# Fox's sums over the values by pairs of heads: values as the loaded operand, probabilities streamed

## What was changed

For a pair of heads the values (128 tokens x 64 channels) are loaded and 128 columns of transposed probabilities are streamed. The even head writes partitions 0 to 63 of the bank, the odd one 64 to 127, in turn, block by block of keys. The result stands by channel and needs no transposes. The denominator and the gate, by token, are multiplied first, and this product is transposed in place of the gated output, copied out by ScalarE, and multiplied in at the end. The transposed probabilities have a set of buffers for each head of a pair, and the pair's sums stand where those of its odd head stood; the even head's place is empty.

```diff
-            def fox_head(h):
-                pe.wait_ge(s_p0, h + 1)
-                pe.wait_ge(s_p1, h + 1)
...
-                at, cols = slice(h % 4 * FOX_D, (h % 4 + 1) * FOX_D), slice(h * FOX_D, (h + 1) * FOX_D)
+            def fox_pair(p):
+
+                pe.wait_ge(s_p0, 2 * p + 2)
+                pe.wait_ge(s_p1, 2 * p + 2)
...
+                if p == 2:
+                    pe.wait_ge(s_gTs, 1)
+                bank, at = (pV, pO)[p // 2], slice(p * P, (p + 1) * P)
                 for j in range(NB):
-                    last = mm((pV, pO)[h // 4][:, at], probsT[:, j, :], vals[:, j, cols], start=(j == 0), stop=(j == NB - 1))
+                    for i in range(2):
+                        cols = slice((2 * p + i) * FOX_D, (2 * p + i + 1) * FOX_D)
+                        last = mm(bank[i * FOX_D:(i + 1) * FOX_D, at], vals[:, j, cols], probsT[i][j // 4][:, j % 4, :],
+                                  start=(j == 0), stop=(j == NB - 1))
                 last.then_inc(s_av, 1)
...
-            def fox_y_transposes(r):
-                pe.wait_ge(s_fo, 3 * r + 3)
-                if r:
-                    pe.wait_ge(s_yl, 3)
+            def fox_gate_transposes(r):
+
+                pe.wait_ge(s_fo, 3 * r + 2)
+                pe.wait_ge(*((s_yr, 1), (s_fo, 3))[r])
                 for i in (2 * r, 2 * r + 1):
-                    last = tp(pV[:, i * P:(i + 1) * P], fox_o[:, i * P:(i + 1) * P], ident)
+                    last = tp((pO, pV)[r][:, i * P:(i + 1) * P], fox_o[:, i * P:(i + 1) * P], ident)
                 last.then_inc(s_yt, 1)
...
-                     29: [lambda: fox_y_transposes(0)], 38: [lambda: fox_y_transposes(1)]}
+                     22: [lambda: fox_gate_transposes(0)], 33: [lambda: fox_gate_transposes(1)]}
...
-                extra.setdefault((*SCORES_AT, i + 4)[h + 1] + 1, []).append(lambda h=h: fox_head(h))
+                if h % 2:
+                    extra.setdefault((*SCORES_AT, i + 4)[h + 1] + 1, []).append(lambda p=h // 2: fox_pair(p))
...
+            def fox_gate_out(r):
+                act.wait_ge(s_yt, r + 2)
+                af(foxT[:, 2 * r:2 * r + 2, :].rearrange("p e t -> p (e t)"), (pO, pV)[r][:, 2 * P * r:2 * P * (r + 1)], ACT.Copy)\
+                    .then_inc(s_gTs, 1)
...
-                if i == 30:
-                    y_out((s_yt, 2), yh[1][:, 0:2, :], pV[:, 0:2 * P])
-                if i == 38:
-                    y_out((s_yt, 3), yh[1][:, 2:4, :], pV[:, 2 * P:])
+                if i in (23, 33):
+                    fox_gate_out(i // 33)
+                if i in (25, 35):
+                    r = i // 35
+                    y_out((s_fo, 3 * r + 3), yh[1][:, 2 * r:2 * r + 2, :], fox_g[:, 2 * P * r:2 * P * (r + 1)])
...
-            def fox_out(r):
+            def fox_gate(r):
...
-                dve.wait_ge(s_av, 4 * r + 4)
-                v.tensor_tensor(fox_o[:, cols].rearrange("p (h d) -> p h d", d=FOX_D), (pV, pO)[r][:, 0:2 * P].rearrange(
-                    "p (h d) -> p h d", d=FOX_D), bc(fox_den[:, heads], FOX_D), ALU.mult).then_inc(s_fo, 1)
-                dve.wait_ge(s_fo, 3 * r + 2)
-                stt(fox_o[:, cols], fox_o[:, cols], 0.5, fox_g[:, cols], ALU.mult, ALU.mult).then_inc(s_fo, 1)
+                stt(fox_o[:, cols].rearrange("p (h d) -> p h d", d=FOX_D), fox_g[:, cols].rearrange("p (h d) -> p h d", d=FOX_D),
+                    0.5, bc(fox_den[:, heads], FOX_D), ALU.mult, ALU.mult).then_inc(s_fo, 1)
+
+            def fox_out(r):
+
+                cols = slice(2 * P * r, 2 * P * r + 2 * P)
+                dve.wait_ge(s_av, 2 * r + 2)
+                dve.wait_ge(s_gTs, r + 1)
+                v.tensor_tensor(fox_g[:, cols], (pV, pO)[r][:, cols], foxT[:, 2 * r:2 * r + 2, :].rearrange("p e t -> p (e t)"),
+                                ALU.mult).then_inc(s_fo, 1)
```

More of the change, by code:

```diff
@@ L205, in hybrid @@
         probs = at("probs", [P, S], F32, RB)
-        probsT = at("probsT", [P, NB, P], F32, RB + 4 * KB)
+        probsT = [[at(f"probsT{i}{r}", [P, 4, P], F32, o) for r, o in enumerate(places)]
+                  for i, places in enumerate(((RB + 4 * KB, RB + 6 * KB), (56 * KB, 60 * KB)))]
         mg_t = at("mg_t", [P, HALF], F32, RB + 8 * KB)
+        foxT = at("foxT", [P, 4, P], F32, RB + 8 * KB)
         fox_o = at("fox_o", [P, HALF], F32, RB + 10 * KB)
@@ L314, in hybrid @@
         s_mv, s_mc, s_kTs, s_ins = sem("ml_v_ready"), sem("ml_state_saved"), sem("own_kT_saved"), sem("own_part_saved")
+        s_gTs = sem("fox_gateT_saved")
         s_pTh, s_yh, s_ple = sem("pT_hi"), sem("y_hi"), sem("ple_saved")
@@ L647, in probs_transposes @@
                 last.then_inc(s_pt, 1)
-            def fox_head(h):
-                pe.wait_ge(s_p0, h + 1)
-                pe.wait_ge(s_p1, h + 1)
-                if h == 0:
+            def fox_pair(p):
+                pe.wait_ge(s_p0, 2 * p + 2)
+                pe.wait_ge(s_p1, 2 * p + 2)
+                if p == 0:
                     pe.wait_ge(s_vs, NB)
                     pe.wait_ge(s_yl, 1)
-                if h == 4:
-                    pe.wait_ge(s_yr, 1)
-                at, cols = slice(h % 4 * FOX_D, (h % 4 + 1) * FOX_D), slice(h * FOX_D, (h + 1) * FOX_D)
+                if p == 2:
+                    pe.wait_ge(s_gTs, 1)
+                bank, at = (pV, pO)[p // 2], slice(p * P, (p + 1) * P)
                 for j in range(NB):
-                    last = mm((pV, pO)[h // 4][:, at], probsT[:, j, :], vals[:, j, cols], start=(j == 0), stop=(j == NB - 1))
+                    for i in range(2):
+                        cols = slice((2 * p + i) * FOX_D, (2 * p + i + 1) * FOX_D)
+                        last = mm(bank[i * FOX_D:(i + 1) * FOX_D, at], vals[:, j, cols], probsT[i][j // 4][:, j % 4, :],
+                                  start=(j == 0), stop=(j == NB - 1))
                 last.then_inc(s_av, 1)
@@ L1033, in probs_out @@
                 act.wait_ge(s_pt, 2 * h + 2)
-                if h:
-                    act.wait_ge(s_av, h)
-                af(probsT[:, 4:8, :].rearrange("p j t -> p (j t)"), pC[:, :], ACT.Copy).then_inc(s_p1, 1)
+                if h > 1:
+                    act.wait_ge(s_av, h // 2)
+                af(probsT[h % 2][1][:, :, :].rearrange("p j t -> p (j t)"), pC[:, :], ACT.Copy).then_inc(s_p1, 1)
+            def fox_gate_out(r):
+                act.wait_ge(s_yt, r + 2)
+                af(foxT[:, 2 * r:2 * r + 2, :].rearrange("p e t -> p (e t)"), (pO, pV)[r][:, 2 * P * r:2 * P * (r + 1)], ACT.Copy)\
+                    .then_inc(s_gTs, 1)
             def own_keys_out(q):
@@ L1477, in probs_out @@
                 dve.wait_ge(s_pt, 2 * h + 1)
-                if h:
-                    dve.wait_ge(s_av, h)
-                v.tensor_copy(probsT[:, 0:4, :].rearrange("p j t -> p (j t)"), pT[:, :]).then_inc(s_p0, 1)
+                if h > 1:
+                    dve.wait_ge(s_av, h // 2)
+                v.tensor_copy(probsT[h % 2][0][:, :, :].rearrange("p j t -> p (j t)"), pT[:, :]).then_inc(s_p0, 1)
             def weight_scores(q):
@@ L1603, in _ @@
                     y_low(1, yl[0][:, :, :], y_rg[:, :, :].rearrange("p e t -> p (e t)"), yh[0][:, :, :])
-                if i == 26:
+                if i in (20, 30):
                     dve.wait_ge(s_og, 4)
[L1606 to L1612, removed]
+                    fox_gate(i // 30)
+                if i in (24, 34):
+                    fox_out(i // 34)
+                if i in (26, 36):
+                    r = i // 36
+                    y_low(2 + r, yl[1][:, 2 * r:2 * r + 2, :], fox_g[:, 2 * P * r:2 * P * (r + 1)], yh[1][:, 2 * r:2 * r + 2, :])
                 for h in range(FOX_H):
```

## The computation

```python
# fq, fk, fv (S, 512): 8 heads of 64; f_gate (S, 512)
s = einsum('bhqd,bhkd->bhqk', qb, kh) * scale + cq[..., :, None] - c[..., None, :]
w = softmax(where(kpos <= qpos, s, -inf), axis=-1)
outs = einsum('bhqk,bhkd->bhqd', w, vh)            # the sums over the values
y_fox = outs * silu(f_gate)
y = concatenate([y_rg, y_fox, y_ml], axis=-1)
h = h + einsum('bse,ed->bsd', y, w_out)            # then a gated second product
```

## Baseline

| | |
|---|---|
| Time, median of 3 runs (lowest to highest) | 423.33 us (404.33 to 427.72) |
| Profiled execution: its time, and the span of its slowest core | 402.4 us, 400.4 us |
| PE busy, PE loads | 376.9 us (94%), 297.1 us (74%) |
| DVE, ACT busy | 213.7 us (53%), 197.9 us (49%) |
| DMA | 45.42 MB, mean 113 GB/s |
| PE busy from 341.30 to 367.00 us | 25.70 of 25.70 us |

### One profiled run, no edit

One profiled execution on the slowest core, in us unless ns is written; L12 is line 12 of the kernel. 1 busy time (PEld: TensorE's weight loads), 2 busy tenths in 40 slices (PEclk: granted clock), 3 DMA queues, 4 the chain that ended last, 5 costly groups with the idle time before them and its releaser, 6 DMA issues. The chain is left out here.

```text
span 400.4 us, 4831 instructions; the slowest of 8 cores (395.9 to 400.4 us)
## 1 busy us (share of the span) xinstructions
PE 376.9 (94%) x1760; PEld 297.1 (74%) x1760; DVE 213.7 (53%) x396; ACT 197.9 (49%) x348; POOL 82.4 (21%) x83
## 2 busy tenths in 40 slices
PE   1999999999999999998999999999999899999684
PEld 0888878777867768776878887888886677878463
DVE  2652654706988726934631124332259866678464
ACT  3666570537559257269301023132165575636574
POOL 0100547421000455300000003654820000000220
PEclk9999999999999999999999999999999999999899
DMA  6989944111101222003200034312416343354941
GB/s 184 315 267 328 298 146 122 61 54 52 27 27 52 72 61 80 1 2 115 96 0 0 2 108 154 98 61 87 138 34 217 120 135 105 119 166 133 286 160 52
DMA packets 24055, 45.42 MB, mean 113 GB/s; under 512 B 2912, under 2 KB 3296, under 8 KB 24032
## 3 DMA queue, kind: packets, MB, share of 16 engines
q1 hardware_dynamic: 23328, 44.43, 35.4%
q10 hardware_dynamic: 704, 0.69, 0.6%
HBM read 44.58 MB, written 0.52 MB: 113 GB/s over the span
## 5 line engine op out<-in xcount | busy, mean ns | idle before, releaser
L430 PE MATMUL pA<-main_h,xh 128*128 128x512 f32 x184 | 76.4, 415 | 0.0
L432 PE MATMUL pA<-main_h,xl 128*128 128x512 f32 x184 | 72.1, 392 | 0.0
L1212 DVE TENSOR_TENSOR main_l<-main_raw,main_h 128x512 fp32r<-128x512 f32 x88 | 60.9, 719 | 20.7 <-ACT main_h L849 20.4
L431 PE MATMUL pA<-main_l,xh 128*128 128x512 f32 x184 | 71.8, 390 | 0.0
L416 POOL CAST own_h<-own_raw 128x512 fp32r<-128x512 f32 x36 | 26.4, 734 | 195.6 <-DMA own_raw<-in_w_own 195.5
L849 ACT ACTIVATE main_h<-main_raw 128x512 fp32r<-128x512 f32 x88 | 51.5, 623 | 16.2 <-DMA main_raw<-in_w_all 9.3
L418 POOL TENSOR_TENSOR own_l<-own_raw,own_h 128x512 fp32r<-128x512 f32 x36 | 49.5, 1374 | 2.9
L432 PEld LDWEIGHTS pA<-main_h,xl 128*128 128x128 f32 x184 | 34.6, 188 | 7.7
L431 PEld LDWEIGHTS pA<-main_l,xh 128*128 128x128 f32 x184 | 34.7, 188 | 7.0 <-issue 1.0
L430 PEld LDWEIGHTS pA<-main_h,xh 128*128 128x128 f32 x184 | 34.6, 188 | 6.9 <-issue 1.0
L430 PE MATMUL pA<-xh,main_h 128*128 128x512 f32 x64 | 27.4, 428 | 0.0
(11 more groups left out here) (346 smaller groups left out, 738.4 us busy)
## 6 DMA issues: line engine op xcount, KB each, us to landing
main_raw<-in_w_all SPq DMA_DIRECT2D x40, 256.0 KB, 4.1
own_raw<-in_w_own SPq DMA_DIRECT2D x36, 256.0 KB, 2.7
main_raw<-in_w_out SPq DMA_DIRECT2D x24, 256.0 KB, 2.8
xraw<-in_xT SPq DMA_DIRECT2D x16, 256.0 KB, 8.2
xn<-in_x SPq DMA_DIRECT2D x8, 512.0 KB, 8.1
main_raw<-in_w_own SPq DMA_DIRECT2D x12, 256.0 KB, 3.8
late_raw<-in_w_gate SPq DMA_DIRECT2D x8, 256.0 KB, 8.0
main_raw<-in_w_gate SPq DMA_DIRECT2D x8, 256.0 KB, 8.8
```

What stands on the lines that cost most here:

```text
L430: mm(bank, st_h, mv_h, start=first, stop=False)
L431: mm(bank, st_h, mv_l, start=False, stop=False)
L432: return mm(bank, st_l, mv_h, start=False, stop=last)
L1212: v.tensor_tensor(main_l[i][:, :], main_raw[i][:, :], main_h[i][:, :], ALU.subtract).then_inc(s_msp, 1)
```

## Forecast, written ahead of the run

The prediction took TensorE to bound the stage: 6.8 us of overlap - 3.0 of waits + 0.4 at the end = 4.2 us gained, about 1%, from 423.33 to 419.0 us, with a range of 399 to 425 us.

## On the chip

New time over old: 0.9952, so close to no change.

The median of 20 runs is 403.01 us against 405.19 us for 20 of the kernel before; the ratio is 0.9952 with a 95% interval from 0.9933 to 0.9970: 1.9 us, or half a per cent, faster. Some executions of every kernel are slowed as a whole, as two of the first three of the kernel before were (423.33 and 427.72 us), so the median that the prediction started from was 18 us too high, and the ratios leave such executions out.

What follows compares the result with a forecast made beforehand.

Steps and rivals of the forecast that it cites:

- The halves run side by side: TensorE's sums: a pair of heads takes 1.7 instead of 3.4 us, so four pairs save 6.8 us.
- an instruction costs about what it did (107 ns): TensorE's sums: streaming 128 instead of 64 columns leaves one instruction's cost about the same, 107 ns before.
- the way to the other side: TensorE's sums: halves do not overlap, a pair still takes 3.4 us; 2.6 us slower, 426 us; no separate chance given.
- Four waits of 0.75 us: TensorE after each of four odd heads' scores: transposes wait some 0.75 us for the exponential, 3.0 us given back.
- The tail, plus 0.4 us: End of the stage: the low part of y, behind the last weight split, comes earlier and releases TensorE, gaining 0.4 us.

## Review

### Why the prediction was wrong

**The cause of what was measured.** The change is half a per cent faster (ratio 0.9952) because the products of two heads overlap in the two halves of TensorE's columns, which saves 5.7 us, while 3.6 us of that come back as waits for the exponential after the odd heads, whose cover the even heads' sums had been, and 0.3 us as a wait for a copy. The rest, 1.8 us, is the time by which the loads of the gate's weights are asked for earlier (56.4 instead of 58.2 us after head 0's scores), and 1.4 us of it reaches the end. What TensorE won behind this point, another 3.3 us, it spends idle.

**Which step failed.** The prediction added up 6.8 us for the overlap, less 3.0 for new waits, plus 0.4 at the tail, for the low part of y (the last input of `w_out`) being ready earlier: 4.2 us. Measured against it, the overlap gave 1.1 us less (5.7), the four waits took 0.6 more (3.6), a wait that was not in the sum took 0.3, and the 0.4 of the tail reached nothing. These add up to 2.4 us of the 4.2. The largest piece is the size of the first term: that a pair's 32 instructions would take no longer than the 16 of one head had. The step whose mechanism was wrong is the tail.

**The halves run side by side: right, the size of the term wrong.** The forecast was 1.7 us for a pair instead of 3.4. It is 1.99, so 1.43 us are saved each time and 5.7 in all, not 6.8. That it is overlap was shown by putting the 16 instructions of the even head ahead of the 16 of the odd one, with loads and widths unchanged: a pair then took 3.35 us, 102 ns for each instruction, and the kernel 407.87 us, 0.65% over the kernel before. So an instruction costs about what it did (107 ns), as was assumed, but alternating the halves brings 59 ns and not half of 102. This is also the way to the other side that the prediction named. It put 2.6 us on it, and 0.65% of 404.85 us is 2.6; the agreement of the size is partly luck, since that forecast held waits of 3.0 us and 0.4 back at the tail, where the loads went out 3.6 us later and nothing came back. The Trainium skill, TensorEngine Tiling (Array Packing), sections Overview and Tiling Modes, says that column tiles of 64 can work in parallel and gives up to 2x for it. The traces agree with the first and show 3.35 / 1.99 = 1.7x for this float32 work.

**Four waits of 0.75 us: right, and too small.** They are 0.9 us each (0.85 until the start and 0.06 for slower first transposes), 3.6 in all. The chain was as long as before: with the changed kernel the exponential starts at 321.25 us, and the transposes 0.15 us after its 1.11 us are over. The rows of the kernel before gave 320.90 - 320.30 = 0.60 us, and such a way of 0.15 us, which the prediction did not write down, makes its 0.75. But the transposes were due 0.1 us earlier than thought. From the first step after the scores to the transposes it had been 318.06 to 322.01, of which the estimate took off the sums' 1.71 us and kept 2.24; without sums in the gap the same way takes 319.52 to 321.66, 2.14 us, since the step behind the sums had started slower as well.

**A wait that was left out.** Ahead of the last pair TensorE waits 0.29 us for VectorE's copy of head 7's probabilities. With it the stage comes to 5.7 - 3.6 - 0.3 = 1.8 us, as the issue of the gate loads shows. (Two transposes of the gate, 0.2 us, that had stood behind this point as transposes of the output now stand ahead of it, so the sum closes to about 0.2 us.) The kernel with the halves one after the other has the same waits and asks for its gate loads 3.6 us later than the kernel before: 3.6 and 0.3 of waits, less 4 x 0.07 for its pairs.

**The tail, plus 0.4 us: the step whose mechanism was wrong.** The prediction read the low part of y behind the last weight split as 0.4 us on the path. In fact both halves of the last y had stood in the engines' queues behind a weight chunk that came late, and TensorE's idle 3 us ahead of its last steps of `w_out` were due to that: it had four steps left, of which only the last needed this chunk. With y ready earlier, the wait shrank from 2.96 to 0.34 us, and three of the four steps were done before it. TensorE ended `w_out` 5.1 us earlier, more than forecast for the whole change. But none of the 3.3 us beyond the stage's 1.8 counted. VectorE adds up h only behind its splits of two gate chunks, and these wait for ScalarE and the DMA; the loads are asked for by a step that lies ahead of the tail, and the DMA is busy with them at shares of 0.83 and more in every window of 2 us from 369.4 to 383.4 us. TensorE waits 3.0 to 5.7 us for h on every core instead. From the gate's first product on, the rest takes 15.6 us before and after.

**What shows that the loads set the end.** With the halves one after the other, `w_out` ended as before the change (68.5 against 68.2 us), the gate loads were asked for 3.6 us later, and the end came 3.7 us later. With the scores spread so that the last pair came behind the step that frees the buffers, TensorE's end of `w_out` was unmoved (63.5 against 63.1 us), all loads went out earlier, those of the gate by 4.7 us, and the end came 3.3 us earlier, ratio 0.9858; there TensorE's end of `w_out` and the splits meet again. Asking for the gate's loads four steps earlier, ahead of four loads of `w_out`, gained nothing: these came late instead and the kernel took 405.38 us. Whether the order of VectorE's queue loses part of the gain stays open. With the additions put first, and part of ScalarE's rounding later, the wait for h fell to about 0.35 us and the gate began 2.4 us earlier, but its own stretch grew from 15.6 to 18.1 us, since splits of VectorE and GpSimd then ran side by side; the end stood at 85.5 us against 85.4, the ratio at 0.9952 again.

**The numbers.** The sum of 4.2 us (1.0%) was 1.8 in the stage, 1.4 at the end in the profiled executions, and 1.9 in the time, whose interval of 0.3 to 0.7% holds the 1.4. The predicted 419.0 us were 16 us above the measured 403.01 because they started from 423.33, where 20 runs give 405.19; the range of 399 to 425 us held the time, and most of its width was this uncertainty, so that it held is no merit of the mechanism. What is left open: the worth of the four waits by themselves at the end, since the kernel without them had moved the loads as well, and why a pair takes 1.99 us and not 1.7.

### What to carry to other kernels

A piece of work is worth more than its own length where it stands in a gap that another engine's chain leaves: before work is merged, ask of each place it is taken from what it was hiding. When the end waits for a block of loads, find the step that releases them: here only time won ahead of that step counted, and 3.3 us won behind it were spent idle. Moving the loads forward in the queue is no way round it if others that are needed first then come late. Products that write different halves of the partitions overlapped here when they alternated in the instruction stream (1.99 us a pair); the same products one half after the other did not (3.35).

### What the runs showed of the hardware

- The order alone of 32 instructions of 128 x 64 by 128 columns in float32 moved their pace from 3.26 / 32 = 102 ns (3.26 us from the first start at 325.88 to the next step) to (328.06 - 326.17) / 32 = 59 ns.
- VectorE's split of a 128 x 512 chunk takes 0.68 us, and 1.2 us where GpSimd is at the same kind of split (the 1.17 us above). Two that ran beside GpSimd's two took 3.06 us for both, with the additions put first:

```profile
379.38 2.98 POOL L425 TENSOR_TENSOR late_l<-late_raw,late_h 128x512 fp32r<-128x512 f32 x2 [1.85 <-ACT late_h L1178]
```

The Trainium skill, SBUF — State Buffer, section Who interferes with whom, says that an operation of VectorE with two inputs from SBUF contends with one of GpSimd that reads SBUF, at a port that the two share. These rows agree with that: both engines are slowed at once, GpSimd to 2.98 us for a pair against 2.50 in the changed kernel, VectorE to 3.06 against 1.28. So bringing h forward also brought two splits into each other's way.
- After 5.72 us without work TensorE's granted clock was 0.50, which is 1.2 GHz of 2.4 (the windows above), and the gate's first products came 0.43 us apart instead of 0.23. After 2.96 us without work the kernel before had 0.50 as well. In the gate it cost nothing that shows: from its first product to its last the mean is 13.5 us before and 13.4 after, although four cores before and at least seven after have products at the slower pace in it.
